# Attention's opening by first and then second spans, with four spaced steps of turned parts and two rows on GpSimd

## The diff under test

It has three parts. The opening of the attention takes the first spans of four units (k2, v2, k1, v1; 512, 512, 320 and 320 tokens) and then their four second spans, and the splits of later units are told apart from the unit marks, so that a split is made after the second span that frees its slot. Group 1 of the norm is turned at steps 88, 90, 92 and 94, two parts each. The last two rows of the norm are scaled on GpSimd, where it was one. Two key tiles and the mask change places in memory.

```diff
--- before.py
+++ after.py
@@ -172,6 +172,7 @@
 LN_BANKS = (4, 5) * (KT // 2) + (3, 3, 4, 4, 5, 5, 2, 2) + (3, 3, 4, 4, 5, 5, 7, 7)
 
 LN_SHARED = KT
+POOL_ROWS = 2
 
 
 class LayerNorm:
@@ -249,9 +250,9 @@
         K, (first, last), k = self.K, LN_TILES[n // KT], n % KT
         if k == 0:
 
-            pe.wait_ge(self.xn_ready, min(last, TT - 1))
+            pe.wait_ge(self.xn_ready, min(last, TT - POOL_ROWS))
             if last == TT:
-                pe.wait_ge(self.last_ready, 1)
+                pe.wait_ge(self.last_ready, POOL_ROWS)
 
         if LN_BANKS[n] in LN_BANKS[:n] and (n < LN_SHARED or n % 2 == 0):
             before = max(x for x in range(n) if LN_BANKS[x] == LN_BANKS[n])
@@ -306,7 +307,8 @@
 
         for n in range(0, KT, 2):
             self.low(pool, n)
-        self.row_gpsimd(pool, TT - 1)
+        for t in range(TT - POOL_ROWS, TT):
+            self.row_gpsimd(pool, t)
 
 
 
@@ -368,8 +370,8 @@
 MOMENTS = {59: (0,), LAST_STEP + 4: (1, 2)}
 DEVIATIONS = {61: (0,), LAST_STEP + 7: (1, 2)}
 SCALES = {62: (0,), LAST_STEP + 5: (1, 2)}
-ROWS = {63: 0, 64: 1, 65: 2, 66: 3, LAST_STEP + 8: 4, LAST_STEP + 9: 5, LAST_STEP + 10: 6}
-TURNED_AT = {0: (65, 66, 66, 67, 68, 68, 69, 70), 1: (88, 88, 89, 89, 90, 90, 91, 91), 2: KT * (len(STEPS) - 1,)}
+ROWS = {63: 0, 64: 1, 65: 2, 66: 3, LAST_STEP + 8: 4, LAST_STEP + 9: 5}
+TURNED_AT = {0: (65, 66, 66, 67, 68, 68, 69, 70), 1: (88, 88, 90, 90, 92, 92, 94, 94), 2: KT * (len(STEPS) - 1,)}
 TURNS_AT = {at: [KT * group + k for k, x in enumerate(steps) if x == at] for group, steps in TURNED_AT.items() for at in steps}
 SPREAD_AT = {min(at + AHEAD, len(STEPS) + EARLY - 1): parts for at, parts in TURNS_AT.items()}
 FILL_KEPT = {min(STEP_AT["fill", 4 * b + 3] + 4, len(STEPS) + EARLY - 1): b for b in range(len(FILL_BLOCKS))}
@@ -1639,14 +1641,19 @@
     return [tiles[t] for t in range(V_TILES)]
 
 
+OPENING_UNITS = 4
+
+
 def attention_schedule():
 
     pieces, order, turns = [], [], []
     unit = 0
 
-    def next_unit():
+    def next_unit(splits=True):
         nonlocal unit
         order.append(("unit", unit))
+        if splits:
+            order.append(("split", unit + AHEAD))
         unit += 1
         return ATT_BASE + unit - 1
 
@@ -1666,17 +1673,23 @@
         first, second = 2 * i - 2, 2 * i - 1
         if i == 0:
 
-            units, halves = [], spans(KEY_SLOTS[2])
-            for step, (x, n) in enumerate(((0, 0), (1, 0), (0, 1), (1, 1))):
-                if n == 0:
-                    units.append(next_unit())
-                kind, g = PAIR_UNITS[x]
-                add(Piece(units[x], kind, (i, g), *halves[n]))
-                if step:
-                    turn("q", step - 1)
+            units = []
+            for n in range(2):
+                for x in range(OPENING_UNITS):
+                    if n == 0:
+                        units.append(next_unit(splits=x == 0))
+                    elif x:
+                        order.append(("split", x + AHEAD))
+                    kind, g = PAIR_UNITS[x]
+                    add(Piece(units[x], kind, (i, g), *spans(KEY_SLOTS[g])[n]))
+                    if n and x:
+                        turn("q", x - 1)
+                    if (n, x) == (1, OPENING_UNITS - 1):
+                        turn("v", i, 0)
+                        turn("v", i, 1)
         if i < PAIRS:
             for x, (kind, g) in enumerate(PAIR_UNITS):
-                if i == 0 and x < 2:
+                if i == 0 and x < OPENING_UNITS:
                     continue
                 u = next_unit()
                 for n, (at, width) in enumerate(spans(KEY_SLOTS[g])):
@@ -1745,14 +1758,14 @@
 
         q_tok = K.gates[:, 0:GROUPS * ATT_OUT].rearrange("p (g c) -> p g c", g=GROUPS)
 
+        kT0 = [sb(f"kT0_{g}", [P, KEY_SLOTS[g]]) for g in (1, 2)]
+        mask = sb("mask", [P, SCORES])
         kT1 = [sb(f"kT1_{g}", [P, KEY_SLOTS[g]]) for g in range(GROUPS)]
-        mask = sb("mask", [P, SCORES])
+        kT = [[sb("kT0_0", [P, KEY_SLOTS[0]]), *kT0], kT1]
         qT = sb("qT", [P, GROUPS, PAIRS, OWN])
-        kT0 = [sb(f"kT0_{g}", [P, KEY_SLOTS[g]]) for g in range(2)]
         q_cos, q_sin = sb("q_cos", [P, 2, ATT_HEADS, ROPE_HALF]), sb("q_sin", [P, 2, ATT_HEADS, ROPE_HALF])
         row_max, neg_max = sb("row_max", [P, ATT_HEADS, 2]), sb("neg_max", [P, ATT_HEADS])
         row_sum, inv_sum = sb("row_sum", [P, ATT_HEADS]), sb("inv_sum", [P, ATT_HEADS])
-        kT = [[*kT0, sb("kT0_2", [P, KEY_SLOTS[2]])], kT1]
 
         vT = [K.acc[:, 2, 0:KEY_SLOTS[0]], K.acc[:, 2, KEY_SLOTS[0]:KEY_SLOTS[0] + KEY_SLOTS[1]], K.acc[:, 3, :]]
         V = K.acc[:, 0:2, :].rearrange("p s (t c) -> p (s t) c", c=P)
@@ -1807,8 +1820,8 @@
             for n in range(EARLY, AHEAD):
                 split(n)
             for what, x in ORDER:
-                if what == "unit":
-                    split(x + AHEAD)
+                if what == "split":
+                    split(x)
                 elif what == "piece":
                     evacuate(x)
                 elif what == "scores":
```

## What the kernel has to compute

```python
h = _layer_norm(ALPHA * h + 0.5 * _swiglu(h, ffn1_w_in[i], ffn1_w_out[i]), ln1_g[i], ln1_b[i])
mix = _token_mix(h, positions, w_mix_in[i], lower_bounds[i], hgrn_norm_g[i],
                 w_proj_attn[i], w_proj_hgrn[i], w_mix_out[i])
...
def _token_mix(h, positions, w_in, lower_bound, norm_g, w_pa, w_pb, w_o):
    z = h @ w_in
    qa, ka, va, qh, fh, ih, gh, gates = jnp.split(z, cuts, axis=-1)
    qa = _partial_rope(qa.reshape(b_, s_, ATT_N_HEADS, ATT_HEAD_DIM), positions)
    ka = _partial_rope(ka.reshape(b_, s_, ATT_N_HEADS, ATT_HEAD_DIM), positions)
    va = va.reshape(b_, s_, ATT_N_HEADS, ATT_HEAD_DIM)
    outs, lses = [], []
    for gi, (window, dilation) in enumerate(ATT_GROUPS):
        sl = slice(gi * ATT_HEADS_PER_GROUP, (gi + 1) * ATT_HEADS_PER_GROUP)
        o_g, lse_g = _dilated_window_attention(qa[:, :, sl], ka[:, :, sl], va[:, :, sl], window, dilation)
...
```

## The kernel as it stood

| | us |
|---|---|
| median of three runs | 1429.72 |
| lowest and highest run | 1428.84, 1439.36 |
| the profiled execution's own time | 1323.62 |
| its span on the slowest core (the cores: 1318.6 to 1321.8) | 1321.8 |

### Profiler output for the unedited kernel

One profiled execution on the slowest core, in us unless ns is written; L12 is line 12 of the kernel. 1 busy time (PEld: TensorE's weight loads), 2 busy tenths in 40 slices (PEclk: granted clock), 3 DMA queues, 4 the chain that ended last, 5 costly groups with the idle time before them and its releaser, 6 DMA issues.

```text
span 1321.8 us, 17535 instructions; the slowest of 8 cores (1318.6 to 1321.8 us)
## 1 busy us (share of the span) xinstructions
PE 1300.1 (98%) x6475; PEld 1081.7 (82%) x6475; DVE 767.2 (58%) x1082; ACT 573.7 (43%) x907; POOL 378.7 (29%) x277
## 2 busy tenths in 40 slices
PE   9999999999999989999989999999999999999997
PEld 7888888888888868888868897988888888877885
DVE  5965445454545578877783424325553442289996
ACT  5423333333333334446784323224532121387885
POOL 0655665466554103040124423222132000010000
PEclk9999999999999989999999999999999999999999
DMA  7243333333335989755663213213511012389993
GB/s 225 65 166 105 136 128 117 105 121 120 103 121 149 255 239 306 213 162 160 194 203 127 64 50 127 67 46 117 166 46 35 32 49 96 127 286 331 338 328 117
DMA packets 78724, 196.32 MB, mean 149 GB/s; under 512 B 9520, under 2 KB 14000, under 8 KB 78640
## 3 DMA queue, kind: packets, MB, share of 16 engines
q1 hardware_dynamic: 77200, 190.49, 45.6%
q10 hardware_dynamic: 1440, 4.72, 1.2%
HBM read 168.70 MB, written 26.48 MB: 148 GB/s over the span
## 4 chain that ended last, share of the span: by engine, by line
PE 90%; DVE 5%; DMA 1%; ACT 1%; SPq 1%; issue 1%; DVEq 0%; ACTq 0%
PE bank L1590 23%; PE bank L165 18%; PE bank L167 18%; PE bank L166 18%; PE bank L2981 2%; PE bank L2985 2%; PE bank L2982 2%; DVE hT_lo L2657 1%; PE bank L2584 1%; PE bank L2571 1%; DMA ffn_lo_raw<-in_units 1%; DVE w_lo L2657 1%; PE bank L2545 1%; DMA ffn_x<-in_xT 1%; PE bank L1994 1%
## 5 line engine op out<-in xcount | busy, mean ns | idle before, releaser
L148 DVE TENSOR_TENSOR w_lo<-w_raw,w_hi 128x1024 fp32r<-128x1024 f32 (+1 forms) x106 | 120.7, 1144 | 135.6 <-ACT w_hi L1528 117.7
L165 PE MATMUL bank<-w_hi,hT_hi 128*128 128x512 f32 x436 | 173.1, 397 | 4.9 <-DVE hT_lo L1197 4.6
L167 PE MATMUL bank<-w_hi,hT_lo 128*128 128x512 f32 x436 | 170.9, 392 | 0.0
L166 PE MATMUL bank<-w_lo,hT_hi 128*128 128x512 f32 x436 | 170.7, 391 | 0.0
L1590 PE MATMUL bank<-hT_hi,w_hi 128*128 128x512 f32 (+2 forms) x448 | 160.3, 358 | 0.0
L1590 PE MATMUL bank<-hT_lo,w_hi 128*128 128x512 f32 (+2 forms) x448 | 158.2, 353 | 0.0
L1590 PE MATMUL bank<-hT_hi,w_lo 128*128 128x512 f32 (+2 forms) x448 | 157.4, 351 | 0.0
L165 PEld LDWEIGHTS bank<-w_hi,hT_hi 128*128 128x128 f32 x436 | 82.6, 189 | 22.6 <-DVE w_lo L148 5.7
L167 PEld LDWEIGHTS bank<-w_hi,hT_lo 128*128 128x128 f32 x436 | 82.4, 189 | 17.6
L1590 PEld LDWEIGHTS bank<-hT_hi,w_hi 128*128 128x128 f32 x448 | 84.4, 188 | 15.0 <-issue 4.7
L166 PEld LDWEIGHTS bank<-w_lo,hT_hi 128*128 128x128 f32 x436 | 82.7, 190 | 16.6
(11 more groups left out here) (416 smaller groups left out, 2970.7 us busy)
## 6 DMA issues: line engine op xcount, KB each, us to landing
w_raw<-in_units SPq DMA_DIRECT2D x138, 512.0 KB, 5.1
acc<-in_units SPq DMA_DIRECT2D x36, 512.0 KB, 18.5
more_raw<-in_units SPq DMA_DIRECT2D x36, 512.0 KB, 18.3
g_rows<-ffn_tiles SPq DMA_DIRECT2D x43, 256.0 KB, 3.7
w_raw<-in_units SPq DMA_DIRECT2D x34, 256.0 KB, 7.1
s_rows<-ffn_s_tile SPq DMA_DIRECT2D x29, 256.0 KB, 2.0
w_raw<-s_rows SPq DMA_DIRECT2D x24, 256.0 KB, 4.7
w_raw<-g_rows SPq DMA_DIRECT2D x22, 256.0 KB, 6.0
```

The lines of the kernel that those rows point to most:

```text
L148: dve.tensor_tensor(self.lo[:, ring_slot(u), 0:width], tile, self.hi[:, ring_slot(u), 0:width].bitcast(F32), ALU.subtract).then_inc(self.r ...
L165: pe.matmul(out, s_hi, m_hi, start=start and x == 0, stop=False, skip_group_check=onto)
L166: pe.matmul(out, s_hi, m_lo, start=False, stop=False, skip_group_check=onto)
L167: last = pe.matmul(out, s_lo, m_hi, start=False, stop=stop and x == n - 1, skip_group_check=onto)
```

## Forecast, written ahead of the run

TensorE was taken to bound the kernel, busy for 98% of the span. Minus 3.0 us at most, plus some tenths of new waits, gave about 2.5 us less than 1429.7: 1427.2 us, range 1421 to 1433.5 us.

## Timing with the edit

Run time stayed within half a per cent, down by 0.19%.

| | before | changed |
|---|---|---|
| median, lowest of 17 runs each | 1325.42, 1323.88 us | 1322.01, 1321.10 us |
| profiled execution | 1323.62 us | 1321.97 us |
| median span of the eight cores | 1321.0 us | 1318.8 us |

The changed kernel takes 0.9981 of the time before, with a 95% interval from 0.9972 to 0.9990: 2.5 us less, 1.3 to 3.7. The medians of the table hold all 17 runs, the ratio only the undisturbed ones, nine of the kernel before and fourteen of the changed one: in a disturbed run of the changed kernel, of 1438.19 us, the cores of one die had a granted clock of 0.87 to 0.89 and took 1419 to 1436 us, beside 1316 to 1321 us on the other, and the three runs shown ahead of the prediction, 1428.84 to 1439.36 us, are of the same height, though their clocks are not on record.

What follows compares the result with a forecast made beforehand.

Steps and rivals of the forecast that it cites:

- the level: Starting time of the whole kernel in the forecast: 1429.7 us, from which about 2.5 us was taken to give 1427.2 us.
- Where the gain lies: Before the opening, late high and low parts idle three projection steps, 3.0 us together; nearly all can go.
- The row on GpSimd: ScalarE's queue ahead of the last projection steps: moving one norm row to GpSimd takes 1.23 us out.
- The pair behind step 97: ScalarE's queue: two turned parts now after step 97's split, 1.10 us less for gains, high halves on top.
- The reordered opening: Attention's first four units: reordered spans remove nothing directly, TensorE busy 10.00 of 10.00 us; some tenths of new wait at most.
- those feared: Opening: units 2 and 3 asked for earlier, perhaps before their splits, 2.00 us for both, with low parts behind.
- GpSimd beside VectorE: Second GpSimd row, ending near 679 us, may slow VectorE a little; worst case, with late splits, 5 us lost, 1431.7 us.

## Looking back

### Why the size of the gain was met and the time was missed

**The main cause.** A projection step of TensorE needs its weights split: ScalarE makes the high part, VectorE the low part from it. The same queue of ScalarE works off the turned parts of the norm (the transposed ones, two at a time: a pair): first those of group 1, the token tiles 4 and 5, then those of group 2, the tiles 6 and 7, whose transposes stand behind the last projection step. The kernel became 2.5 us faster (0.9981, 0.9972 to 0.9990) because the pairs of group 1 were spread out in that queue, from one at every step to one at every second step, and the last pair moved behind the splits that TensorE's last projection steps wait for. With the pairs turned at steps 88, 90, 92 and 94 and nothing else changed, the waits of TensorE between 685 and 694 us fell from 3.29 to 0.56 us and the time to 0.9973 (0.9962 to 0.9984).

**How that works in the trace.** A projection step takes TensorE 1.4 us, or 1.8 with the transposes of a pair of parts. ScalarE needs 0.95 us for the step's split and 1.8 us for a pair (two gains and two high parts, about 0.9 us a part). With a pair at every step that is 2.75 us, and TensorE waited about 1 us at each of three steps in a row. With a pair at every second step ScalarE needs 3.7 us for two steps and TensorE 3.2, and waits of 0.35 and 0.22 us are left. This timeline of ScalarE of the kernel before shows the pairs between the splits, here around step 94's split:

```profile
684.17 0.55 ACT L292 ACTIVATE ffn_y<-bank,ffn_cols 128x256 f32<-128x256 f32 x1
684.75 0.42 ACT L296 ACTIVATE hT_hi<-ffn_y 128x256 fp32r<-128x256 f32 x1
685.08 0.55 ACT L292 ACTIVATE ffn_y<-bank,ffn_cols 128x256 f32<-128x256 f32 x1
685.66 0.42 ACT L296 ACTIVATE hT_hi<-ffn_y 128x256 fp32r<-128x256 f32 x1
685.98 1.04 ACT L141 ACTIVATE w_hi<-w_raw 128x1024 fp32r<-128x1024 f32 x1
686.93 0.55 ACT L292 ACTIVATE ffn_y<-bank,ffn_cols 128x256 f32<-128x256 f32 x1
```

**The wrong step: the level.** The prediction took 2.5 us from 1429.7 us, the median of three runs, and gave 1427.2 us with a range of 1421 to 1433.5. The kernel before takes 1325.4 us in its median of 17 runs, and the change 1322.0. The starting term was about 104 us too high; its profiled execution, 1323.62 us with spans of 1318.6 to 1321.8 us and a granted clock of 0.995 to 0.999 on all cores, stood beside it and said so. The durations of the sum were read from that execution, and its level should have been used with them, or a range given that held both. The difference itself, 2.5 us, is what was measured, but two errors in its terms, told below, cancelled: that it fits so closely is in part luck.

**Where the gain lies: right.** The prediction named the late chain of high and low parts ahead of the last projection steps, with at most 3.0 us from three waits. 2.72 us of waits went (3.29 to 0.57, a fourth wait of 0.27 included), and TensorE reached the transposes of group 2 2.94 us earlier. The two numbers differ because each wait also costs an overlap and a slow start of the matmul stream, 0.27 us together, and because 0.3 us of waiting at step 93 is hidden behind transposes (both are worked out in the last section).

**The row on GpSimd: mis-sized.** The sum counted 1.23 us for it. With the row moved and nothing else, the waits fell from 3.29 to 3.09 us and the time stayed (0.9995, 0.9986 to 1.0004). ScalarE, rid of the row, waited 0.85 us for the first transposes: without the row the next item in its queue is not there yet. A busy share of 96% from 670 to 680 us in the kernel before could not show this.

**The pair behind step 97: right.** It was counted with 1.10 us for the gains and the high parts on top. The pair takes ScalarE 1.8 us, and its split of step 96 starts 1.9 us earlier (687.78 instead of 689.7). With only the last pair late, TensorE reached group 2's transposes 1.48 us earlier.

**The gaps between the other pairs: a term that was not in the sum.** With a gap in front but all four pairs ahead of step 96's split, TensorE came 0.92 us earlier and 2.56 us of waits stayed; with both, gaps and last pair late, it came 2.78 us earlier. At step 96 the missing term shows at VectorE: before, it got the splits of steps 95 and 96 back to back and was done with the second 2.2 us after ScalarE; now it is done 1.3 us after. With only the last pair late it was still 2.4. By chance this missing 1.0 us made up for the 1.0 us that the row was counted with in excess. All these runs fit one account: a step waits for the turned parts that ScalarE has to work off before that step's split.

**The reordered opening: right in kind.** The prediction said that it removes nothing, and that some tenths of new wait come with it. Alone it measured 1.0000 (0.9992 to 1.0009). From group 2's transposes to the third turn of values it takes 43.23 us instead of 42.80, so it costs 0.4 us; 0.2 of them is the wait for a bank that the queries' last turn had just filled. That wait was not among those feared: units 2 and 3 are ready in time, since their low parts start at 701.72 us and take 2.60 for both, and TensorE goes on to unit 2 at 704.31. The room that it gives to the last low parts is not used: with the row and the gaps but the old opening, the last low part was made by 702.45 us, the second span started at 706.37 without a wait, and the ratio was 0.9977 (0.9968 to 0.9986). With 2.94 won ahead of it and 0.4 lost in it, 2.5 us are left, which is what the ratio gives; the 0.4 is read from traces, as the times alone, with 0.9992 to 1.0009, can't show it.

**GpSimd beside VectorE: right, and harmless.** With two rows on GpSimd (8.46 us together), one more low part of a weight unit runs slow, 2.06 instead of 1.22 us:

```profile
678.00 2.06 DVE L148 TENSOR_TENSOR w_lo<-w_raw,w_hi 128x1024 fp32r<-128x1024 f32 x1
```

The Trainium skill, in "SBUF — State Buffer", section "Who interferes with whom", says that a VectorE instruction with two inputs in SBUF contends with a GpSimd instruction that reads SBUF. The trace agrees that they interfere, but by 0.84 us for each row of 4.2 us, while the other low parts beside the same rows kept their 1.2 us. VectorE waited 0.89 us for ScalarE right after, so TensorE saw none of it.

### What to carry to other kernels

Before the cost of an item is counted as won because the item leaves a queue, look at the item behind it: if that one isn't there yet, the time turns into idle time, as 0.85 of the row's 1.23 us did. Where side work is laid between the steps of a pipeline, count the producer's time per step, with the side work in it, against the consumer's, and put the last of it behind the last thing that the consumer waits for; a slot every second step did it here. And take the level of a forecast from the same execution as its durations: three runs 8% above a profiled one at full clock are a warning, not a base.

### What the hardware showed unexpectedly

A TensorScalar row of 128x1024 on GpSimd, 4.2 us long, slowed one of the VectorE subtractions beside it, from 1.22 to 2.06 us, and left the others alone. The slow one was each time the one that ran when the row ended: in the changed kernel the second row ends at 678.99 us, and the subtraction runs from 678.00 to 680.06; in the kernel before the row ends at 674.68, and it runs from 673.68 to 675.74.

A wait of TensorE costs more than its idle time. In the stream the 128x512 matmuls start 0.23 us apart and are shown 0.39 us long, so that they overlap by 0.16. The first after a wait overlaps with nothing, and the next follows it after 0.34 us instead of 0.23: by these starts a wait costs 0.16 + 0.11 = 0.27 us on top. Four waits of 3.29 us in all thus cost 4.37 us in the kernel before; the two of 0.57 us in the changed kernel cost 1.11, and the 0.31 us hidden at step 93 make it 1.42. The difference is 2.95 us, and 2.94 were measured. With only the last pair late, two waits went and 0.92 us of idle, 1.46 us by the same count, and 1.48 were measured.
